# Folding an input RMSNorm into the matmul that turns x, with constant matmuls under the loads and a reordered start

**Trace summary.** The page is one execution under the profiler, slowest core; times in us unless marked ns, Lnnn a source line. Parts: engine busy times, 40 slices in busy tenths (PEclk is TensorE's granted clock), DMA queues, the critical chain, the costliest instruction groups (busy, mean ns, idle before and its releaser), DMA issues.

```text
span 2580.7 us, 53242 instructions
## 1 busy us (share of the span) xinstructions
PE 2516.3 (98%) x19512; PEld 2449.7 (95%) x19512; DVE 1672.6 (65%) x3160; ACT 1124.3 (44%) x1800; POOL 18.4 (1%) x41
## 2 busy tenths in 40 slices
PE   6999999999999999999999999989999999999998
PEld 4999999999999999999999999979999999999997
DVE  4767877787787866669886665555555555554444
ACT  5544545444454534554335333453333333333332
POOL 1000000000000000000000000000000000000000
PEclk9999999999999999999999999989999999999999
DMA  4666667666566769445467766536555555564443
GB/s 117 201 183 175 184 180 213 181 190 190 174 190 187 210 174 234 135 118 154 150 170 210 200 200 209 174 118 174 166 165 167 164 163 165 167 198 159 162 161 120
DMA packets 656126, 448.68 MB, mean 174 GB/s; under 512 B 71160, under 2 KB 645896, under 8 KB 654816
## 3 DMA queue, kind: packets, MB, share of 16 engines
q1 hardware_dynamic: 638112, 433.44, 57.1%
q10 hardware_dynamic: 17824, 12.78, 1.7%
HBM read 409.35 MB, written 36.76 MB: 173 GB/s over the span
## 4 chain that ended last, share of the span: by engine, by line
PE 93%; DVE 3%; DMA 1%; ACT 1%; issue 1%; SPq 0%; ACTq 0%; DVEq 0%
PE acc L2008 28%; PE acc L2009 27%; PE acc L2010 27%; PE side L1995 3%; PE side L2326 1%; PE side L2091 1%; PE side L2174 1%; DVE w_lo L1282 1%; PE side L2361 1%; PE side L2362 1%; PE side L2164 1%; PE side L2346 1%; ACT w_hi L790 0%; PE acc L1995 0%; DMA h<-in_state_ssm_dram 0%
## 5 line engine op out<-in xcount | busy, mean ns | idle before, releaser
L1282 DVE TENSOR_TENSOR w_lo<-raw,w_hi 128x1024 fp32r<-128x1024 f32 (+2 forms) x692 | 830.4, 1208 | 692.1 <-ACT w_hi L790 687.6
L790 ACT ACTIVATE w_hi<-raw 128x1024 fp32r<-128x1024 f32 (+2 forms) x692 | 716.6, 1045 | 1035.3 <-PE acc L2010 987.5
L2008 PE MATMUL acc<-h_hi,w_hi 128*128 128x288 f32 x3472 | 1052.5, 303 | 6.5 <-DVE w_lo L1282 6.5
L2010 PE MATMUL acc<-h_hi,w_lo 128*128 128x288 f32 x3472 | 1026.7, 296 | 0.0
L2009 PE MATMUL acc<-h_lo,w_hi 128*128 128x288 f32 x3472 | 1025.4, 295 | 0.0
L2008 PEld LDWEIGHTS acc<-h_hi,w_hi 128*128 128x128 f32 x3472 | 655.9, 189 | 24.9 <-issue 17.0
L2009 PEld LDWEIGHTS acc<-h_lo,w_hi 128*128 128x128 f32 x3472 | 655.4, 189 | 0.3
L2010 PEld LDWEIGHTS acc<-h_hi,w_lo 128*128 128x128 f32 x3472 | 654.5, 189 | 0.0
L2008 PE MATMUL acc<-f_hi,w_hi 128*128 128x288 f32 x704 | 208.5, 296 | 0.0
L2010 PE MATMUL acc<-f_hi,w_lo 128*128 128x288 f32 x704 | 207.7, 295 | 0.0
L2009 PE MATMUL acc<-f_lo,w_hi 128*128 128x288 f32 x704 | 207.5, 295 | 0.0
(11 more groups left out here) (364 smaller groups left out, 2880.5 us busy)
## 6 DMA issues: line engine op xcount, KB each, us to landing
raw<-in_w_in_dram SPq DMA_DIRECT2D x512, 256.0 KB, 3.2
raw<-in_w_ffn_up_dram SPq DMA_DIRECT2D x352, 256.0 KB, 3.3
raw<-in_w_ffn_down_dram SPq DMA_DIRECT2D x160, 256.0 KB, 3.0
raw<-in_w_ssm_out_dram SPq DMA_DIRECT2D x128, 256.0 KB, 3.6
raw<-in_w_glu_dram SPq DMA_DIRECT2D x128, 256.0 KB, 3.5
h<-in_state_ssm_dram SPq DMA_DIRECT2D x64, 256.0 KB, 4.4
out_ssm_sample_dram<-h SPq DMA_DIRECT2D x64, 256.0 KB, 2.7
raw<-in_w_out_dram SPq DMA_DIRECT2D x64, 256.0 KB, 3.1
```

Source lines behind the costliest of these rows:

```text
L790: copy = lambda out, in_, **k: nc.scalar.activation(out, in_, ACT.Copy, **k)
L1282: tt(w_lo[:, slot, 0:n], raw[:, slot, 0:n], w_hi[:, slot, 0:n].bitcast(F32), ALU.subtract).then_inc(lo_ready, 1)
L2008: mm(o_, wh, xh[:, kt, :], start=first and i == 0, stop=False)
L2010: done = mm(o_, wl, xh[:, kt, :], start=False, stop=last and i == n - 1)
```

**Starting point.**

| what | before |
|---|---|
| measured time, median of 3 | 2584.72 us |
| the profiled execution's own time | 2582.62 us |
| its span in the trace | 2580.7 us |
| TensorE matmul busy | 2516.3 us (98%) |
| VectorE busy | 1672.6 us (65%) |
| ScalarE busy | 1124.3 us (44%) |
| TensorE's share of the chain that ended last | 93% |
| DMA mean rate | 174 GB/s |

**Reference program.**

```python
def rms_norm(x, g):
    y = x * lax.rsqrt(jnp.mean(x * x, axis=-1, keepdims=True) + EPS)
    return y * g

h = rms_norm(x, norm_mix_pre)
proj = h @ w_in                      # z | x,B,C | dt | u | gate_a | gate_b
dt = jax.nn.softplus(dt_raw + dt_bias)
acs = jnp.cumsum(dt * -jnp.exp(a_log), axis=2)    # within chunks of 128 tokens
# conv, SSD scan, gated norm, w_ssm_out; S5 branch, w_glu; w_out;
# then RMSNorm, residual, SwiGLU (w_ffn_up, w_ffn_down), RMSNorm, residual
```

**Change tried.**

- x is loaded in three parts, the sample rows first, each with its own semaphore; `norm_mix_pre` is loaded ahead of the other parameters, and the conv history after the dt weights.
- A square root of a constant runs on ScalarE before the squares.
- 1/rms is multiplied into three diagonal matrices `xsc`. The transposes of x become float32 matmuls of x by `xsc`, which turn and scale at once, in six PSUM banks. ScalarE rounds with the norm weight as its scale straight from PSUM to `h_hi`; VectorE forms `h_lo` straight from PSUM. The tiles `xts` and `hf` and the spread of 1/rms are gone.
- TensorE runs 72 matmuls of constants (`WARM`) from when `ident` is made.
- The dt chunks stand between the turns of x, and their splits between the tiles on ScalarE and VectorE. The turn of dt comes after one full chunk, the running sums after four, and ScalarE's and VectorE's parts of dt lie between splits.

The two kernels compute the same.

```diff
+WARM = 72
...
+        x_bank = [*acc[1:4], *side[1:4]]
...
+            sp.dma_start(xnat[0:32, 2, :], a['x_sample'].rearrange("b t d -> (b t) d")).then_inc(sem("x_landed"), 16)
             for c, (t0, n) in enumerate(TOK[:2]):
-                sp.dma_start(xnat[:, c, :], a['x_prompt'][0, t0:t0 + n, :]).then_inc(sem("x_landed"), 16)
-            sp.dma_start(xnat[0:32, 2, :], a['x_sample'].rearrange("b t d -> (b t) d")).then_inc(sem("x_landed"), 16)
+                sp.dma_start(xnat[:, c, :], a['x_prompt'][0, t0:t0 + n, :]).then_inc(sem(f"x_landed{c}"), 16)
...
-            conv_history(0)
             for c in range(4):
                 load(c, 0, c, rows(w_in, c)[:, :, OFF_DT:OFF_DT + P], n=512)
+            conv_history(0)
             for t in range(8, 28):
                 group_chunk(t, -1)
-                if t == 16:
+                if t == 20:
...
+            act.dma_start(vraw[0:16, 2, :], a['norm_mix_pre'][0].rearrange("(i p) -> i p", p=P)).then_inc(sem("pre_landed"), 16)
...
-            act.wait_ge(sem("x_landed"), 48)
-            for c, (t0, n) in enumerate(TOK):
-                wait(act, "x_squared", c)
-                nc.scalar.activation(x_sq[0:n, :], xnat[0:n, c, :], ACT.Square, accum_out=sx[0:n, c:c + 1]).then_inc(sem("x_squared"), 1)
-            act.wait_ge(sem("x_squared"), 3)
-            act.wait_ge(sem("masks_made"), 26)
-            nc.scalar.activation(sx[:, 0:2], sx[:, 0:2], ACT.Sqrt, scale=1.0 / D_MODEL, bias=eps1[:, 0:1]).then_inc(sem("x_rms"), 1)
-            nc.scalar.activation(sx[0:32, 2:3], sx[0:32, 2:3], ACT.Sqrt, scale=1.0 / D_MODEL, bias=eps1[0:32, 0:1]).then_inc(sem("x_rms"), 1)
-            act.wait_ge(sem("x_rstd_spread"), 1)
-            copy(rstd[:, :], s3[:, 0:T]).then_inc(sem("rstd_copied"), 1)
-            for i in range(KT):
-                act.wait_ge(sem("x_turned"), i + 1)
-                if i >= 3:
-                    act.wait_ge(sem("h_scaled"), i - 2)
-                copy(xts[:, i % 3, :], acc[i % 4][:, 0:T]).then_inc(sem("xT_copied"), 1)
-                if i:
-                    act.wait_ge(sem("h_scaled"), i)
-                    copy(h_hi[:, i - 1, :], hf[:, (i - 1) % 3, :]).then_inc(sem("h_rounded"), 1)
-            act.wait_ge(sem("h_scaled"), KT)
-            copy(h_hi[:, KT - 1, :], hf[:, (KT - 1) % 3, :]).then_inc(sem("h_rounded"), 1)
-
             def split(c, q, slot, n=1024):
 
                 act.wait_ge(landed[slot], q * 32 + 32)
                 if not isinstance(c, int) or c >= RING:
                     act.wait_ge(multiplied, c - (RING - 1))
                 copy(w_hi[:, slot, 0:n], raw[:, slot, 0:n]).then_inc(hi_ready, 1)
+
+            act.wait_ge(sem("masks_made"), 26)
+            nc.scalar.activation(sx[:, 3:4], eps1[:, 0:1], ACT.Sqrt)
+            for k, (c, landed_) in enumerate(((2, "x_landed"), (0, "x_landed0"), (1, "x_landed1"))):
+                n = TOK[c][1]
+                act.wait_ge(sem(landed_), 16)
+                wait(act, "x_squared", k)
+                nc.scalar.activation(x_sq[0:n, :], xnat[0:n, c, :], ACT.Square, accum_out=sx[0:n, c:c + 1]).then_inc(sem("x_squared"), 1)
+            act.wait_ge(sem("x_squared"), 3)
+            nc.scalar.activation(sx[:, 0:2], sx[:, 0:2], ACT.Sqrt, scale=1.0 / D_MODEL, bias=eps1[:, 0:1]).then_inc(sem("x_rms"), 1)
+            nc.scalar.activation(sx[0:32, 2:3], sx[0:32, 2:3], ACT.Sqrt, scale=1.0 / D_MODEL, bias=eps1[0:32, 0:1]).then_inc(sem("x_rms"), 1)
+            act.wait_ge(sem("vec_ready"), 1)
+            for i in range(KT):
+                act.wait_ge(sem("x_turned"), i + 1)
+                copy(h_hi[:, i, :], x_bank[i % 6][:, 0:T], scale=vec[:, N_PRE + i:N_PRE + i + 1]).then_inc(sem("h_rounded"), 1)
+                for c in {3: (0,), 7: (1, 2), 11: (3,)}.get(i, ()):
+                    split(c, 0, c, 512)
...
-            for c in range(4):
-                if c < LEAD:
-                    split(c, 0, c, 512)
-            for t in range(4):
-                split(t + LEAD, (t + LEAD) // 4, (t + LEAD) % 4, 512 if t == 0 else 1024)
+            for t in range(1, 4):
+                split(t + LEAD, (t + LEAD) // 4, (t + LEAD) % 4)
             side_work(5, -1, 1, False, True)
             act.wait_ge(multiplied, 4)
...
             for t in range(8, 28):
                 split_at(-1, t)
+                if t == 8:
+                    act.wait_ge(sem("dt_biased"), 1)
+                    nc.scalar.activation(dw[:, 1, :], dw[:, 0, :], ACT.Abs).then_inc(sem("dt_act"), 1)
+                    act.wait_ge(sem("dt_act"), 1)
+                    nc.scalar.activation(dw[:, 2, :], dw[:, 1, :], ACT.Exp, scale=-1.0).then_inc(sem("dt_act"), 1)
+                    nc.scalar.activation(rowv[:, 1, :], rowv[:, 1, :], ACT.Exp).then_inc(sem("a_exp"), 1)
+                    act.wait_ge(sem("dt_u"), 1)
+                    nc.scalar.activation(dw[:, 4, :], dw[:, 3, :], ACT.Ln).then_inc(sem("dt_act"), 1)
+                if t == 12:
+                    act.wait_ge(sem("acs_turned"), 1)
+                    copy(acsT[:, :], s1[0:HEADS, 0:T]).then_inc(sem("acs_copied"), 1)
+                    nc.scalar.activation(eacT[:, :], s1[0:HEADS, P:T], ACT.Exp).then_inc(sem("acs_copied"), 1)
+                    act.wait_ge(sem("acs_copied"), 2)
+                    act.dma_start(acs_dram, acsT[:, :]).then_inc(sem("acs_stored"), 16)
+                    act.dma_start(eac_dram, eacT[:, :]).then_inc(sem("acs_stored"), 16)
+                if t == 14:
+                    act.wait_ge(sem("dec_raw"), 1)
+                    nc.scalar.activation(tokv[:, DEC:CDEC + 1, :], tokv[:, DEC:CDEC + 1, :], ACT.Exp).then_inc(sem("dec_ready"), 1)
                 side_work(t, -1, 1, False, True)
             for t in range(28):
...
-            dve.wait_ge(sem("masks_made"), 26)
-            for r in (1, 2):
-                dve.tensor_copy(bmask[32 * r:32 * r + 32, :], bmask[0:32, :])
+            vs = sem("vec_ready")
             dve.wait_ge(sem("vec_turned"), 1)
-            vs = sem("vec_ready")
-            dve.tensor_copy(vec[:, 0:64], s0[:, 0:64]).then_inc(vs, 1)
+            dve.tensor_copy(vec[:, 0:16], s0[:, 0:16]).then_inc(vs, 1)
+            dve.wait_ge(sem("x_rms"), 2)
+            dve.reciprocal(sx[:, 0:2], sx[:, 0:2]).then_inc(sem("x_rstd"), 1)
+            dve.reciprocal(sx[0:32, 2:3], sx[0:32, 2:3]).then_inc(sem("x_rstd"), 1)
+            dve.wait_ge(sem("x_rstd"), 2)
+            for c, (t0, n) in enumerate(TOK):
+                ts(xsc[0:n, c, 0:n], ident[0:n, 0:n], sx[0:n, c:c + 1], None, ALU.mult).then_inc(sem("x_scales"), 1)
+            dve.wait_ge(vs, 1)
+            for i in range(KT):
+                dve.wait_ge(sem("h_rounded"), i + 1)
+                stt(h_lo[:, i, :], x_bank[i % 6][:, 0:T], vec[:, N_PRE + i:N_PRE + i + 1], h_hi[:, i, :].bitcast(F32),
+                    ALU.mult, ALU.subtract).then_inc(sem("h_ready"), 1)
+                for c in {3: (0,), 7: (1, 2), 11: (3,)}.get(i, ()):
+                    split(c, c, 512)
+            dve.wait_ge(sem("vec_turned"), 2)
+            dve.tensor_copy(vec[:, 16:64], s0[:, 16:64]).then_inc(vs, 1)
             ts(vec[:, 64:304], s0[:, 64:304], 0.5, None, ALU.mult).then_inc(vs, 1)
             dve.tensor_copy(vec[:, 304:352], s0[:, 304:352]).then_inc(vs, 1)
             d2 = rowv[:, 2, :].rearrange("p (i h) -> p i h", h=2)
             dve.tensor_copy(dcol[0:64, :], d2[0:64, :, 0]).then_inc(vs, 1)
             dve.tensor_copy(dcol[64:P, :], d2[64:P, :, 1]).then_inc(vs, 1)
-            dve.wait_ge(sem("x_rms"), 2)
-            dve.reciprocal(sx[:, 0:2], sx[:, 0:2]).then_inc(sem("x_rstd"), 1)
-            dve.reciprocal(sx[0:32, 2:3], sx[0:32, 2:3]).then_inc(sem("x_rstd"), 1)
-            dve.wait_ge(vs, 5)
-            dve.wait_ge(sem("rstd_copied"), 1)
-            for i in range(KT + 1):
-                if i < KT:
-                    dve.wait_ge(sem("xT_copied"), i + 1)
-                    wait(dve, "h_ready", i - 2)
-                    stt(hf[:, i % 3, :], xts[:, i % 3, :], vec[:, N_PRE + i:N_PRE + i + 1], rstd[:, :],
-                        ALU.mult, ALU.mult).then_inc(sem("h_scaled"), 1)
-                if i >= 1:
-                    dve.wait_ge(sem("h_scaled"), i)
-                    dve.wait_ge(sem("h_rounded"), i)
-                    tt(h_lo[:, i - 1, :], hf[:, (i - 1) % 3, :], h_hi[:, i - 1, :].bitcast(F32), ALU.subtract).then_inc(sem("h_ready"), 1)
+            dve.wait_ge(sem("masks_made"), 26)
+            for r in (1, 2):
+                dve.tensor_copy(bmask[32 * r:32 * r + 32, :], bmask[0:32, :])
+            dve.wait_ge(vs, 6)
...
-            pe.wait_ge(sem("masks_made"), 26)
-            pe.wait_ge(sem("params_landed"), 16 * 12)
-            for src, n, col in ((2, 112, 0), (0, 96, 112), (1, 96, 208), (3, 48, 304)):
-                last = turn(s0[:, col:col + n], vraw[0:n, src, :])
-            last.then_inc(sem("vec_turned"), 1)
-            pe.wait_ge(sem("x_rstd"), 2)
```

(123 more changed lines are left out.)

**After the run.** New time over old: 0.9976, so close to no change.

The changed kernel takes 2579.75 us, the median of 11 runs (2575.52 to 2585.1 us), beside 2587.65 us for the kernel before, the median of 11 runs (2582.43 to 2592.6 us). The ratio, taken over all these runs, is 0.9976, 95% interval 0.9965 to 0.9986: a gain of 2587.65 x 0.0024 = 6.2 us (3.6 to 9.1 us), where 12.4 us were forecast; the two medians alone stand 7.9 us apart. The median lies 0.75 us above the predicted range. The profiled execution took 2584.58 us, one of the longer ones, so its end says less than its start.

A forecast was written before the change was run, and what follows sets the result against it. TensorE was taken as the bound almost everywhere. The fourth full chunk's 14.0 us, less 2.1 us for the running sums and 1 us for new waits, plus about 1.5 us of slow stretch, gave 12.4 us less: 2572.3 us, range 2567 to 2579 us.

The forecast's parts named there:

- TensorE is the bound, and its idle time in the first 70 us is what can be won: Whole kernel: TensorE bounds almost everywhere, so the change wins only where it starts late or idles, the first 70 us.
- the start: Up to the first full weight chunk: TensorE ends the dt part near 40.5 us, full chunks begin near 41 us.
- A tile of x: Scaling turns of x: two of 128x128 plus one of 32 cost about 0.7 us per tile, 11.2 us for 16.
- The clock in the turns: Turns of x and dt chunks: sized at 0.7 us a tile and 0.128 us a dt matmul, no slow clock.
- The start of the turns: Behind the constant matmuls: scales ready at about 18 us, the 72 constants end at 20.5 us.
- the other terms: Rest of the start: 48 dt matmuls 6.2 us, small turns 2.5 us, weights coming in meanwhile.
- what lies behind: From the full chunks on: fourth starts near 50.7 us instead of 64.73 us; TensorE-bound behind, so the shift survives.
- new waits: Among the full weight chunks: 1 us of the 14.0 us gained goes to them.
- The rival named in the prediction: Constant matmuls slow throughout, 0.59 us each or 43 us, turns held until 45 us, about 2599 us; slower: chance 0.05.

**Why the prediction was wrong: the direction came, half of the size did not.**

**The main cause.** The gain of 6.2 us comes from the new place of the dt work (the turn of dt after one full weight chunk, the running sums after four, ScalarE's and VectorE's parts of dt between splits), and the rebuilt input norm with its constant matmuls adds nothing that the times show. With the new dt order alone put into the kernel before, the ratio was 0.9970 (0.9958 to 0.9981); with the new start alone it was 1.0006 (0.9994 to 1.0018); with both it is 0.9976 (0.9965 to 0.9986). The prediction had the first full chunk start 6.8 us earlier than before; it started 3.1 us later, and that step failed.

**Right: TensorE is the bound, and its idle time in the first 70 us is what can be won.** Before, TensorE waited 1.65 us ahead of the dt transposes, 0.50 us ahead of the running sums and 2.62 us ahead of the fourth full chunk. The middle one, from TensorE's timeline of the kernel before:

```profile
56.48 0.43 PE L2057 MATMUL side<-tokv,tri 128*128 128x64 f32 x2 [0.50 <-DVE tokv L1545]
```

And twice the granted clock fell to 0.50 behind a wait: 14 steps of 0.24 us in place of 0.133 us from 48.61 to 51.97 us, and 14 again from 65.64 to 69.00 us. After, none of these is left. In the kernel with the new dt order alone the turn of the first group's conv rows, behind which all kernels stop alike, came 9.2 us earlier: 4.8 us of waits, 28 x 0.107 = 3.0 us of slow steps, 0.8 us by which the clock happened to rise earlier in the dt chunks, and 0.6 us not told apart. The Trainium skill, "TensorE: Matmul & The Clock Gate", Part 1, has the clock fall after idle time; the trace agrees that the falls stand behind waits, but the page speaks of longer gaps than the 1.04, 1.65 and 2.62 us behind which it fell here, and the measurement decides. The same Part calls the moment of the clock's change variable from run to run; the trace agrees: the kernel before and the one with the new dt order alone do the same up to the dt chunks and began these at 37.21 and 37.13 us, and the clock rose at 41.7 us in one and at 40.0 us in the other.

**Wrong: the start.** I had the first full chunk at 41 us, 6.8 us earlier than before (47.82 us); the profile has it at 50.88 us, 3.1 us later. Three terms were mis-sized, all in one direction:

- *A tile of x.* I took 0.7 us, from two matmuls of 128 columns with 64-column weights. It takes 0.98 us at full clock: 16 x 0.28 = 4.5 us. The tile is two float32 matmuls of 128 columns and one of 32, and each shows as two weight loads and two matmuls. I gave the one of 32 columns next to nothing. In the trace it takes about a third of the tile: 0.33 us from its start to the next, beside 0.64 us for the two of 128 columns together. With plain transposes in the same place a tile took 0.53 us. So the scaling, which before rode on VectorE's pass beside it, went onto the engine that is the bound. The Trainium skill, "FP8 and Floating Point Precision", section "TensorE Precision Notes", gives true float32 four passes through the array. By it a tile's 288 columns would need 4 x 288/2.4 GHz = 0.48 us as an estimate; the trace's 0.98 us is twice that.
- *The clock in the turns.* I let it stay up. Behind 18 us of unbroken constants TensorE stood idle for 1.04 us, and the granted clock was then 0.50 until 36.97 us. Eight tiles took 12.4 us and 12 dt matmuls 3.0 us. With the turn of the norm weight put ahead of the constants there was no idle stretch, the clock stayed at 1.00, and the same work took 7.7 and 1.7 us: 6.0 us less.
- *The start of the turns*, 21.56 us and not 20.5 us: 1.1 us. The constants ended close to where I put them, but VectorE stood in order behind a turn that TensorE made only after them.

The kernel before had already shown what a float32 matmul of 32 columns takes, 0.23 us from its start to the next:

```profile
58.43 0.30 PE L2061 MATMUL side<-btri,tokv 32*64 32x32 f32 x2
58.66 0.40 PE L2008 MATMUL acc<-h_hi,w_hi 128*128 128x288 f32 x1
```

The three terms make 11.6 us, less 1.7 us by which the other terms came cheaper: 9.9 us, the whole distance from 41 to 50.88 us. The overlap of the dt chunks with the turns could not hide any of it, since both are TensorE's work.

**Right by half: what lies behind.** With continuous work from 50.88 us on, the fifth full chunk started at 66.32 us, 3.2 us ahead of before. I had allowed 1 us for new waits, and there were none. Of the forecast 12.4 us, about half was left in the measured times.

**The rival named in the prediction did not come.** The constants did not run slowly throughout: they took 18.34/72 = 0.25 us each, not 0.59 us, and the kernel did not go near 2599 us. (That figure was also too high by its own terms: turns 24.5 us later than forecast make 2572.3 + 24.5 = 2596.8 us.)

**What stays open.** The profile's start gains only 3.1 us where the times gain 6.2 us (3.6 to 9.1 us). With the norm weight turned ahead of the constants the trace is 3.9 us ahead of the changed kernel's at the conv rows, but the ratio is the same (0.9978). Without any constants the trace is 2.6 us ahead and the ratio worse (0.9990). Part of the reason is in the record: behind the conv rows the seven profiled executions take 2466.1 to 2475.7 us for the same work, and they differ there mostly in how long the granted clock stood at 0.50, 47 us in the kernel before and 63 us with the norm weight turned first. One place where it shows, from 985 to 1012 us, first in the kernel before and then in the one with the norm weight turned first:

```profile
985.00:1012.00 27.00, 21.13 (x151) 0.87 1.11 249
985.00:1012.00 27.00, 18.48 (x125) 0.81 1.02 229
```

The single executions say the same: of the changed kernel's 11, the three fastest (2575.5 to 2576.5 us) had a mean granted clock of 0.990, the slowest (2585.1 us) 0.985. Taking away a stretch of 13.7 us at 0.50 should lift the mean over 2580 us by 0.0026; with the norm weight turned first it rose only from 0.9882 to 0.9886. So either the slow stretch is not there in every execution of the changed kernel, though three profiles of kernels with the 1.04 us idle stretch all have one, or the clock is lost again further on; this was not separated. What one slow stretch costs in the measured times is therefore not settled; that the new start as a whole brings no gain that the times show is. It was also not tested which piece of the new dt order (the later turn, the later sums, or the dt parts between the splits) is worth how much.

**What to carry to other kernels.**

When TensorE is the bound, a scale folded into its matmul as a float32 diagonal is not free (0.98 us a tile beside 0.53 us for plain transposes), even where it saves the pass of another engine; the cheap win is to move a chain of small dependent steps (here dt, softplus, running sums) so that enough independent matmuls stand between each step and its use. A filler that is meant to keep the clock up should not stand in front of an operation that another engine waits for: here VectorE's inputs were ready at 16.84 us and it went on at 20.55 us. In the traces the clock stayed up only where the filler reached the real work without a break, though the measured times (0.9978 with, 0.9976 without) do not show a gain from it. When a change has several parts, run each alone: here one part showed all of the gain.

**What the runs showed that was not expected.**

- TensorE was busy throughout, and yet its clock stayed low in some stretches. The constants, float32 matmuls of 128 columns in a row, began at half pace and were at the full pace after 4 to 6 us in the four kernels that have them. During the scaling turns of x, which kept TensorE just as busy in the profile, the clock never rose: about 10 us at 0.50 in the changed kernel, and without constants 1.71 us a tile from 17.79 us for 13.7 us, until the first dt chunk. It did not rise in transposes either: before, TensorE's 48 transposes filled 13.83 us, 0.86 us a tile, and the weight matmuls behind them still began with steps of 0.24 us. In the six kernels whose clock was low there, it rose 2.6 to 4.5 us into the weight matmuls. Where the clock was already up, both forms ran at it: scaling turns at 0.98 us a tile and transposes at 0.53 us. The Trainium skill, "TensorE: Matmul & The Clock Gate", Part 4, says that full clock does not engage for transposes; the trace agrees in that it never rose in them, but transposes that followed weight matmuls at 1.00 kept the full pace. Why the scaling turns behaved otherwise than the constants was not tested.
- The column of the granted clock reads 1.00 before its first change, even at half pace. In the kernel without constants the two windows below have the same granted clock, and tiles of 1.71 us stand in the first and of 0.98 us in the second; the count of matmuls tells the level:

```profile
26.00:28.00 2.00, 2.00 (x8) 1.00 0.10 21
...
36.00:38.00 2.00, 2.00 (x14) 1.00 0.99 271
```

- A head start is not handed on whole. With transposes in place of the scaling turns the kernel was 13.1 us ahead of the one before at the conv rows and 8.8 us at the end of its span (2571.9 us beside 2580.7 us). The clock accounts for about that much: behind the conv rows it stood at 0.50 for 57 us, and for 47 us in the kernel before.
